# Hybrid attention, pooling and Hyena backbone on one core: a three-copy spectrum evacuation on ScalarE moved from ahead of the first norm's modulation to behind it

## The chip, the cores and the metric

The kernel runs on one core of one Trainium2 chip. Times are device microseconds (us) of one execution of the whole program. The engines are PE (TensorE, the matrix engine; PEld is its weight load), DVE (VectorE), ACT (ScalarE), POOL (GpSimd) and SP (SyncE, which here issues DMAs). Each engine runs its own instructions in order, and the engines wait for one another on semaphores.

## The reference, cut to what matters

Two layers work on 256 latent and 256 context tokens of width 1024. The kernel's opening, all that the change touches, computes the modulated norm of layer 0, its input projection, and the spectra of the Hyena filters:

```python
hl = modulate(rms_norm(xl, norm1_g[l]), ml[:, :, 0], ml[:, :, 1])
hc = modulate(rms_norm(xc, norm1_g[l]), mc[:, :, 0], mc[:, :, 1])
pl = hl @ w_in
...
hh = jnp.sin(fr * (z @ w1.astype(f32) + b1.astype(f32)))
hh = jnp.sin(fr * (hh @ w2.astype(f32) + b2.astype(f32)))
hh = (hh @ w3.astype(f32)).reshape(n, HY_ORDER, 2, BRANCH_WIDTH)
hh = hh * jnp.exp(-t * deltas)[:, None, None, :]
...
return jnp.fft.rfft(buf, axis=0)
```

The filter has two orders (HY_ORDER = 2), and each needs its own spectrum. What follows in each layer (attention, pooling, the long convolutions that read the spectra, the merge, the experts) isn't changed.

## The kernel before, in words

All activations are kept with features on the partitions: the 1024 features are eight blocks of 128 (k = 0 to 7), and a block of both token streams is one tile of 128x512. Matmuls of the projection run in three products of split operands: a weight tile w is split into w_hi (ACT, L1864) and w_lo = w - w_hi (POOL, L833), an activation block h into h_hi (ACT, `lead_h`, L1805) and h_lo = h - h_hi (DVE, `trail_h`, L2254), and PE adds h_hi with w_hi (L1020), h_hi with w_lo (L1021) and h_lo with w_hi (L1022).

**The opening norm.** DVE and ACT pass each block k between them. DVE scales the block by the inverse root (L2241), ACT modulates its latent half (L1790, in `norm_act_scale`) and DVE its context half (L2246), ACT writes h_hi of the whole block (L1805), and DVE writes h_lo (L2254). DVE's order is hand-written: the scaling runs one block ahead of the context half, and h_lo trails by three blocks (k-3).

**The filter spectra.** PE makes the filter's taps in the time domain (`filters`, L1070), DVE multiplies them by the decay and forms sums and differences (`taps`, L2310 to L2321), and PE transforms the sums (`spectra_a`, L1079 and L1082) and the differences (`spectra_b`, L1092 and L1097). Both halves of a spectrum land in PSUM banks 2 and 3 and are copied out by ACT: `spectrum_a` (L1829, L1830) and `spectrum_b` (L1835, L1836, and one row of the Nyquist bank 4, L1838). Four banks serve each `filters` call, and three of them are banks 2, 3 and 4 for both orders: `fbank = [[bank[i] for i in (2, 3, 4, x)] for x in (0, 5)]`. So the taps of order 1 may be written only once the spectrum of order 0 has been copied out. PE waits for that in `filters(l, 1)`:

```python
if o:
    pe.wait_ge(m_tk[l], 3 * l + 1)
    pe.wait_ge(f_a[l], 6 * l + 4)
```

In layer 0, `f_a` is raised by the two sines, by `spectrum_a` and by the last copy of `spectrum_b`: that is the fourth.

**The order on PE.** The opening's matmuls are in one written order: the rest of the modulation products and `spectra_b(0, 0)`, then `filters(0, 1)`, then the projection. The projection's first two tiles (g = 0 and 1) go abreast, block by block, as h_lo of each block comes (a wait on `h_l` for each k); tile g = 2 follows, then `spectra_a(0, 1)`, tile 3, `spectra_b(0, 1)`, and on. ABREAST is 2 in layer 0. A tile is 24 matmuls of 512 columns, and tiles 0 and 1 together are 48.

**The order on ACT.** After the sines, the root and `spectrum_a(0, 0)`, ACT copies the modulation rows out (L1819), writes w_hi of tiles 0 and 1 (`lead_in`, L1864), does `spectrum_b(0, 0)`, then `norm_act_scale(0, ...)`, then w_hi of tile 2 and the first evacuations of the convolution (L1889). In DVE's order, `gate_scales(0, 0)` (L2327 to L2333) and `taps(0, 1)` come behind the norm, and the convolution's taps (L2366, L2368) behind those.

**The weights.** SP streams w_in in pieces of 1 MB, two tiles each, through a ring of three slots (RS = 3), and w_hi and w_lo have four slots (WS = 4), filled two tiles ahead (AHEAD = 2).

Of the kernel before, what the change touches and what calls it, by code (L numbers as in the profile page):

```python
# [120 lines left out]
def build(nc, a, out):  # L121
    ctx = ExitStack()
    with ctx:
# [361 lines left out]
        def mod_of(l, i, n, s):  # L485

            return mods[:, i:i + n, s] if l == 0 else mods_next[:, MOD_T * s + i:MOD_T * s + i + n]
# [71 lines left out]


        split_c = [kind in ("in", "out") or kind == "merge" and i % 3 != 1 for kind, _, i in order]

        def half_at(l, q):
# [1196 lines left out]
        def _(act):  # L1760
# [13 lines left out]
            def norm_act_root(inst, cols, nstream, first=0):  # L1774
                for k in range(first, DK):
                    norm_square(inst, cols, nstream, k)
                act.wait_ge(n_a, inst + 1)
                A(nrm[:, 2, 0:cols], nrm[:, 0, 0:cols], ACT.Abs_reciprocal_sqrt).then_inc(n_s, 1)

            def norm_act_scale(inst, cols, nstream):  # L1780
                hT = hTs[inst]
                for k in range(DK):
                    act.wait_ge(n_x, inst * DK + k + 1)
                    if inst == 4:
                        A(hT[:, k, 0:cols], hT[:, k, 0:cols], ACT.Identity, scale=fin_g[:, k:k + 1]).then_inc(n_h, 1)
                        continue
                    w = inst % 2
                    if w == 0:
                        v = hT[:, k, 0:SEQ]
                        A(v, v, ACT.Identity, scale=gs[:, 0, k, 0:1], bias=mod_of(inst // 2, k, 1, 0)  # L1790
                          ).then_inc(n_h, 1)
                        if k:
                            lead_h(inst, k - 1)
                        continue

                    v = hT[:, k, 0:SEQ]
                    A(v, v, ACT.Identity, scale=gs[:, w, k, 0:1],
                      bias=mod_of(inst // 2, 3 * w * DK + k, 1, 0)).then_inc(n_h, 1)
                if inst in (0, 2):
                    lead_h(inst, DK - 1)  # L1800

            def lead_h(inst, k):
                act.wait_ge(n_h, inst * DK + k + 1)
                act.wait_ge(n_c[0], inst * DK + k + 1)
                A(h_hi[:, k, :], hTs[inst][:, k, :], ACT.Copy).then_inc(h_h, 1)  # L1805
# [26 lines left out]
            def spectrum_b(l, o):  # L1832

                act.wait_ge(f_p[l], 8 * l + 5 + 3 * o)
                A(spec[:, o, 2, :], bank[2][:, :], ACT.Copy).then_inc(act_c, 1)  # L1835
                A(spec[:, o, 3, :], bank[3][:, :], ACT.Copy)  # L1836
                act.wait_ge(act_c, 2 * l + o + 1)
                A(spec[0:1, o, 2, :], bank[4][0:1, :], ACT.Copy).then_inc(f_a[l], 1)  # L1838
# [13 lines left out]
            for l in range(DEPTH):  # L1852
# [20 lines left out]
                    lead_in(q)  # L1873
                if l:
                    norm_act_root(2 * l, NT, 2)
                else:
                    spectrum_b(l, 0)
                act.wait_ge(m_d[l], 2 * l + 1)
                norm_act_scale(2 * l, NT, 2)

                for g in range(12):
                    if g + AHEAD >= ABREAST[l]:
# [1167 lines left out]
```

## Time and profile before

| what | value |
|---|---|
| median of 3 runs | 1567.48 us (1567.27 to 1571.9) |
| the profiled execution's own time | 1569.26 us |
| its span in the trace | 1567.6 us |
| mean granted clock of TensorE, share of full | 0.973 |
| PE busy | 1471.8 us (94%) |
| DVE, ACT, POOL busy | 877.5, 632.7, 406.1 us |
| DMA | 362.78 MB, mean 231 GB/s |

The times are of whole executions; the profile is of one of them, and its clock starts at the span's start. Busy shares are averages over stages that have different limits, so the stage around the change is read from its own stretch of the trace. The granted clock is the share of full speed that TensorE was given: 1.00 is 2.4 GHz and 0.50 is 1.2 GHz.

### The profile page before, as it was taken

The numbers are of one execution on the slowest core, as the hardware profiler recorded it, in microseconds if no ns is written. First come the engines' busy times: TensorE is split into PE (matmuls) and PEld (weight loads), VectorE is DVE, ScalarE is ACT, GpSimd is POOL, SyncE is SP. The second block draws the span as 40 slices with busy tenths as digits, with TensorE's granted clock in tenths as the row PEclk, the third lists the DMA queues.
The fourth block names the chain that finished last, engine by engine and source line by source line (L and its number), as shares of the span: only waits on it lengthen the run. The fifth ranks groups of instructions, "written<-read, shape, count | busy, mean of one in ns | idle before, by whom it ended". The sixth has DMA issues, their size and how long they took to land.

```text
span 1567.6 us, 20695 instructions
## 1 busy us (share of the span) xinstructions
PE 1471.8 (94%) x8212; PEld 1086.9 (69%) x8212; DVE 877.5 (56%) x1266; ACT 632.7 (40%) x853; POOL 406.1 (26%) x367
## 2 busy tenths in 40 slices
PE   6999999899999997899999999999988997999997
PEld 2588788657777784678888874697868995445444
DVE  4725556774222347799999967664783566111112
ACT  2532222264222335477787755442264443010102
POOL 0446334201333440111101013473414661000000
PEclk9999999999999998899999999998999999999997
DMA  8423211376456573799999983252304766899993
GB/s 330 147 81 107 81 55 59 133 279 223 160 191 205 190 277 126 267 370 403 406 409 405 397 314 122 65 185 81 102 22 152 259 233 276 329 420 420 422 421 133
DMA packets 116898, 362.78 MB, mean 231 GB/s; under 512 B 7774, under 2 KB 73632, under 8 KB 85952
## 3 DMA queue, kind: packets, MB, share of 16 engines
q1 hardware_dynamic: 109296, 334.62, 56.5%
q0 software_dynamic: 7504, 26.81, 4.6%
q8 instruction: 67, 1.10, 0.3%
q14 instruction: 31, 0.25, 0.0%
HBM read 349.86 MB, written 11.53 MB: 231 GB/s over the span
## 4 chain that ended last, share of the span: by engine, by line
PE 49%; DVE 10%; issue 2%; ACT 1%; DMA 0%; POOL 0%; DVEq 0%; PEldq 0%; ACTq 0%
PE bank L1020 9%; PE bank L1021 9%; PE bank L1022 9%; PE bank L1540 7%; PE bank L1579 4%; PE bank L1493 2%; PE bank L1479 1%; PE bank L1549 1%; PE bank L1504 1%; PE bank L1097 1%; PE bank L1231 1%; PE bank L1606 1%; PE bank L1011 1%; PE bank L1607 1%; DVE mix L2403 0%
## 5 line engine op out<-in xcount | busy, mean ns | idle before, releaser
L833 POOL TENSOR_TENSOR w_lo<-ring,w_hi 128x256 fp32r<-128x256 f32 (+1 forms) x300 | 347.8, 1188 | 515.0 <-ACT w_hi L1864 515.0
L1020 PE MATMUL bank<-h_hi,w_hi 128*128 128x512 f32 (+1 forms) x768 | 272.1, 354 | 8.8 <-POOL w_lo L833 3.4
L1021 PE MATMUL bank<-h_hi,w_lo 128*128 128x512 f32 (+1 forms) x768 | 263.1, 343 | 0.0
L1022 PE MATMUL bank<-h_lo,w_hi 128*128 128x512 f32 (+1 forms) x768 | 263.0, 342 | 0.0
L1020 PEld LDWEIGHTS bank<-h_hi,w_hi 128*128 128x128 f32 x768 | 146.5, 191 | 41.1 <-issue 16.5
L1021 PEld LDWEIGHTS bank<-h_hi,w_lo 128*128 128x128 f32 x768 | 146.6, 191 | 16.8 <-issue 1.4
L1022 PEld LDWEIGHTS bank<-h_lo,w_hi 128*128 128x128 f32 x768 | 146.5, 191 | 16.8
L1020 PE MATMUL bank<-w_hi,h_hi 128*128 128x512 f32 (+1 forms) x384 | 141.8, 369 | 6.7 <-DVE h_lo L2785 3.1
L1864 ACT ACTIVATE w_hi<-ring 128x1024 fp32r<-128x1024 f32 x120 | 125.4, 1052 | 40.5 <-PE bank L1020 31.4
L1021 PE MATMUL bank<-w_hi,h_lo 128*128 128x512 f32 (+1 forms) x384 | 138.1, 360 | 0.0
L1022 PE MATMUL bank<-w_lo,h_hi 128*128 128x512 f32 (+1 forms) x384 | 137.7, 359 | 0.0
L2561 DVE SCALAR_TENSOR_TENSOR mix<-mix,bank 128x512 f32<-128x512 f32 (+1 forms) x48 | 26.5, 553 | 168.5 <-PE bank L1022 116.7
L1020 PEld LDWEIGHTS bank<-w_hi,h_hi 128*128 128x128 f32 x384 | 74.1, 193 | 17.7 <-issue 3.7
L2043 ACT ACTIVATE mix<-bank 128x256 f32<-128x256 f32 (+1 forms) x39 | 18.8, 481 | 165.9 <-PE bank L1022 164.2
L2617 DVE TENSOR_TENSOR w_lo<-ring,w_hi 128x2048 fp32r<-128x2048 f32 x32 | 73.3, 2292 | 17.4 <-ACT w_hi L2073 17.4
L1022 PEld LDWEIGHTS bank<-w_lo,h_hi 128*128 128x128 f32 x384 | 74.0, 193 | 10.8
L1021 PEld LDWEIGHTS bank<-w_hi,h_lo 128*128 128x128 f32 x384 | 74.1, 193 | 10.4 <-issue 0.5
L2617 DVE TENSOR_TENSOR w_lo<-mix,w_hi 128x2048 fp32r<-128x2048 f32 x32 | 73.1, 2284 | 2.3 <-ACT w_hi L2073 2.3
L2073 ACT ACTIVATE w_hi<-mix 128x2048 fp32r<-128x2048 f32 x32 | 61.4, 1918 | 22.1 <-PE bank L1022 22.1
L994 POOL TENSOR_SCALAR mix<-xT,fin_g 128x256 f32<-128x256 f32 x4 | 3.6, 919 | 253.8 <-DVE xT L2917 253.8
L2073 ACT ACTIVATE w_hi<-ring 128x2048 fp32r<-128x2048 f32 x32 | 61.2, 1915 | 19.3 <-PE bank L1022 19.3
L1540 PE MATMUL bank<-operands_plain,mix 128*64 128x512 f32 x248 | 63.9, 594 | 0.0
(367 smaller groups left out, 2865.6 us busy)
## 6 DMA issues: line engine op xcount, KB each, us to landing
ring<-in_w_in SPq DMA_DIRECT2D x52, 1024.0 KB, 5.0
mix<-in_w_gate_e SPq DMA_DIRECT2D x40, 1024.0 KB, 7.8
ring<-in_w_up_e SPq DMA_DIRECT2D x38, 1024.0 KB, 8.1
mix<-in_w_down_e SPq DMA_DIRECT2D x25, 1024.0 KB, 8.3
ring<-in_w_mod SPq DMA_DIRECT2D x24, 1024.0 KB, 6.0
ring<-in_w_down_e SPq DMA_DIRECT2D x23, 1024.0 KB, 7.5
mix<-in_w_mod SPq DMA_DIRECT2D x19, 1024.0 KB, 4.9
operands_plain<-in_w_up_e SPq DMA_DIRECT2D x16, 1024.0 KB, 12.3
```

The lines of the kernel that those rows point to most:

```text
L833: last = pool.tensor_tensor(w_lo[:, slot, k:k + n], rview(raw, 8)[:, k:k + n, x * P:(x + 1) * P], w_hi[:, slot, k:k + n].bitcast(F32), ALU ...
L1020: first = mm(dst, stat[0], mov[0], start=start, stop=False)
L1021: mm(dst, stat[1], mov[0], start=False, stop=False)
L1022: return first, mm(dst, stat[0], mov[1], start=False, stop=stop)
L1493: last = mm(bank[i][:, k * P:(k + 1) * P], htok[:, j, (4 * i + k) * P:(4 * i + k + 1) * P], hot_rows[l][e % 2][:, j, :], start=j == 0, sto ...
L1540: last = mm(dst[x * M:(x + 1) * M, :], heT[:, 0, 4 * h + k, x * M:(x + 1) * M], raw(l, c)[:, k * FF:(k + 1) * FF], start=h + k == 0, stop= ...
L1579: last = mm(y_bank[o][x * M:(x + 1) * M, :], hidT[:, 0, 2 * h + k, x * M:(x + 1) * M], raw(l, c)[:, k * D + o * 512:k * D + (o + 1) * 512] ...
L1864: A(w_hi[:, slot], rview(raw, 8)[:, :, x * P:(x + 1) * P], ACT.Copy).then_inc(w_h, 1)
L2043: A(gate_t[:, m % 2, 0:T], gate_v, ACT.Tanh, scale=0.5).then_inc(g_t[l], 1)
L2073: A(xhi[c % XH], raw(0, c), ACT.Copy).then_inc(x_wh, 1)
L2561: last = V.scalar_tensor_tensor(gated, gate_t[:, m % 2, 0:T], 1.0, bank[2 + m % 2][:, 0:T], ALU.add, ALU.mult)
L2617: V.tensor_tensor(xlo[c % XH], raw(0, c), xhi[c % XH].bitcast(F32), ALU.subtract).then_inc(x_wd, 1)
```

## The change

One call moves within ACT's order in layer 0: `spectrum_b(0, 0)`, three copies out of PSUM, stood ahead of the wait for the modulation values and of `norm_act_scale(0, ...)`, and stands behind them. Neither its copies nor its semaphores are changed, and no other engine's order is. In layer 1, ACT's order stays as it was.

```diff
                 if l:
                     norm_act_root(2 * l, NT, 2)
-                else:
-                    spectrum_b(l, 0)
                 act.wait_ge(m_d[l], 2 * l + 1)
                 norm_act_scale(2 * l, NT, 2)
+                if l == 0:
+                    spectrum_b(l, 0)
```

The moved function, which is not changed:

```python
def spectrum_b(l, o):
    act.wait_ge(f_p[l], 8 * l + 5 + 3 * o)
    A(spec[:, o, 2, :], bank[2][:, :], ACT.Copy).then_inc(act_c, 1)
    A(spec[:, o, 3, :], bank[3][:, :], ACT.Copy)
    act.wait_ge(act_c, 2 * l + o + 1)
    A(spec[0:1, o, 2, :], bank[4][0:1, :], ACT.Copy).then_inc(f_a[l], 1)
```

## Rows read from the trace of the kernel before

**Rows 1.** The page: busy time of each engine, and TensorE's granted clock in 40 slices

```profile
PE 1471.8 (94%) x8212; PEld 1086.9 (69%) x8212; DVE 877.5 (56%) x1266; ACT 632.7 (40%) x853; POOL 406.1 (26%) x367
...
PEclk9999999999999998899999999998999999999997
```

**Rows 2.** Busy time by stretch (columns in the first line)

```profile
core 0: us, PE busy (x) PEld busy (x) DVE busy (x) ACT busy (x) POOL busy (x), PEclk, DMA share, GB/s
...
50.70:54.60 3.90, 2.01 (x9) 0.78 (x8) 2.83 (x5) 3.84 (x8) 2.65 (x4) 1.00 0.06 11
54.60:66.30 11.70, 11.62 (x49) 8.85 (x50) 11.44 (x25) 7.61 (x14) 2.85 (x4) 1.00 0.26 89
...
66.30:160.00 93.70, 93.70 (x404) 73.76 (x403) 46.67 (x69) 26.85 (x33) 50.75 (x64) 1.00 0.27 90
```

**Rows 3.** PE in order of time: start, us, line, form, count, idle before

```profile
47.05 3.68 PE L1097 MATMUL bank<-mix,dft_f 128*128 128x512 f32 x8
52.45 1.99 PE L1070 MATMUL bank<-mix 64*128 64x512 f32 x8 [1.72 <-ACT mix L1838]
54.68 0.47 PE L1020 MATMUL bank<-h_hi,w_hi 128*128 128x512 f32 x1 [0.24 <-DVE h_lo L2254]
...
66.26 0.39 PE L1020 MATMUL bank<-h_hi,w_hi 128*128 128x512 f32 x1
...
71.70 3.60 PE L1079 MATMUL bank<-mix,dft_f 128*128 128x512 f32 x8
```

**Rows 4.** ACT in order of time

```profile
50.76 0.60 ACT L1835 ACTIVATE mix<-bank 128x512 f32<-128x512 f32 x1 [4.08 <-PE bank L1097]
...
51.73 0.57 ACT L1838 ACTIVATE mix<-bank 1x512 f32<-1x512 f32 x1
52.21 1.08 ACT L1790 ACTIVATE mix<-mix,mods,gs 128x256 f32<-128x256 f32 x2
...
61.06 0.63 ACT L1805 ACTIVATE h_hi<-mix 128x512 fp32r<-128x512 f32 x1 [0.19 <-DVE mix L2246]
61.60 1.04 ACT L1864 ACTIVATE w_hi<-ring 128x1024 fp32r<-128x1024 f32 x1
```

**Rows 5.** DVE in order of time

```profile
50.09 0.81 DVE L2246 TENSOR_SCALAR mix<-mix,gs,mods 128x256 f32<-128x256 f32 x1
50.82 1.21 DVE L2241 TENSOR_TENSOR mix<-xT,mix 128x512 f32<-128x512 f32 x1
51.95 0.81 DVE L2246 TENSOR_SCALAR mix<-mix,gs,mods 128x256 f32<-128x256 f32 x1
53.84 0.69 DVE L2254 TENSOR_TENSOR h_lo<-mix,h_hi 128x512 fp32r<-128x512 f32 x1 [1.07 <-ACT h_hi L1805]
54.45 0.69 DVE L2241 TENSOR_TENSOR mix<-xT,mix 128x512 f32<-128x512 f32 x1
...
63.59 2.48 DVE L2310 TENSOR_TENSOR mix<-bank,mix 128x512 f32<-128x512 f32 x4
...
72.94 0.73 DVE L2366 SCALAR_TENSOR_TENSOR mix<-bank,par,mix 128x510 f32<-128x510 f32 x1
```

**Rows 6.** POOL, its split of the first two weight tiles

```profile
45.82 7.53 POOL L833 TENSOR_TENSOR w_lo<-ring,w_hi 128x256 fp32r<-128x256 f32 x8 [45.25 <-ACT w_hi L1864]
```

**Rows 7.** PE behind two longer idle spells, in order of time

```profile
292.19 1.22 PE L1253 MATMUL bank<-mix,square 128*128 128x256 f32 x2 [4.97 <-DVE mix L2472]
...
651.99 0.76 PE L1020 MATMUL bank<-w_hi,h_hi 128*128 128x512 f32 x1 [3.08 <-DVE h_lo L2785]
```

**Rows 8.** Busy time and granted clock behind those spells (columns as in rows 2)

```profile
292.19:297.19 5.00, 5.00 (x16) 4.11 (x17) 3.80 (x9) 0.00 (x0) 0.00 (x0) 0.72 0.64 210
651.99:659.99 8.00, 8.00 (x25) 6.41 (x26) 5.61 (x4) 2.62 (x3) 2.91 (x1) 0.70 0.96 375
```

**Rows 9.** PE's longest waits of the whole run for DVE: us in total, times, longest

```profile
PE bank L1253 <- DVE mix L2472: 6.0, 2, 5.0
...
PE bank L1226 <- DVE mix L2417: 4.3, 2, 2.3
```

## The prediction

> **What bounds the kernel now.** I read the page first. PE is busy for 94% of the span, and its clock is at full almost throughout [rows 1]. That is an average, so next come the stretches. From 66.3 to 160 us PE is busy for the whole 93.7 us at full clock while DVE works 46.7 of them [rows 2]: once the projection runs, PE is the bound and the others keep up. Whatever delays PE's arrival there is paid in full. Just before, PE is busy for only 2.01 us of the 3.90 between 50.7 and 54.6. The order of PE says why [rows 3]: the spectrum products of order 0 (L1097) end at 50.73, then PE idles 1.72 us for ACT's copy L1838, the last of spectrum_b, and at 52.45 come the eight filter products of order 1 (L1070). The projection starts at 54.68 when the first h_lo is there.
>
> So one wait has two sides. The norm stands behind spectrum_b on ACT, and DVE idles 1.07 us for the first h_hi [rows 5]: that the change removes. But PE, too, stands behind spectrum_b, with filters(0, 1) ahead of the projection in its one written order. From 54.60 to 66.30 PE multiplies blocks as the norm delivers them: it is busy 11.62 of 11.70 us and reaches tile 2 at 66.26 [rows 2, 3]. That overlap of norm and projection hangs on spectrum_b being early.
>
> **The change part by part.** It removes and adds no instruction, nor a DMA. It moves three ACT copies behind sixteen ACT operations (eight L1790, eight L1805).
>
> *The norm's start.* ACT no longer holds it. But the norm doesn't gain what ACT gains, since DVE did its own work until its wait: a context half at 51.95 and, behind that, h_lo of block 0. The instruction after such a context half starts 0.73 us after it (50.09 to 50.82 [rows 5]), so h_lo of block 0 starts at 52.68 and not at 53.84. It now falls beside POOL, whose split of the first weight tiles runs to 53.35 [rows 6]. Beside POOL the 128x512 scaling takes 1.21 us, and h_lo of block 0 without it 0.69 [rows 5]. So the operation behind it, at 54.45 before, comes between 52.68 + 0.61 + 0.52 = 53.81 (0.61 is the present step from 53.84 to 54.45, 0.52 the difference of the two durations) and 54.45. I take 53.80: 0.65 us gained; the ends are 0 and 1.07. A loss is excluded, as DVE waits for less than before. From there on DVE is busy without a break (11.44 of 11.70 us, [rows 2]), so the gain stays 0.65 and doesn't grow. The Trainium skill (SBUF — State Buffer, "Who interferes with whom") says that a DVE instruction with two SBUF inputs contends with a GpSimd one that reads SBUF; the 1.21 against 0.69 us agree. By that section's rule that a blocked instruction waits for a whole one of the other engine, the delay would be one POOL operation, 7.53/8 = 0.94 us, in place of 0.52, and the gain an estimated 0.2.
>
> *spectrum_b behind the norm.* ACT's last h_hi starts at 61.06 and the next ACT operation 0.54 us later, at 61.60 [rows 4]. Less 0.65, spectrum_b starts at 60.95. Its copies take from 50.76 to 52.30 (51.73 + 0.57), 1.54 us, and PE started 0.15 us later, at 52.45 [rows 3, 4]. So filters(0, 1) starts at 60.95 + 1.54 + 0.15 = 62.64, which is 10.2 us later than before.
>
> *PE behind it.* The eight filter products take 1.99 us, of which 0.16 lies beside the next matmul (a projection matmul lasts 0.39 and the next starts 0.23 behind it: 24 of them fill 66.26 to 71.70, 5.44 us [rows 3]): 1.83, to 64.47. All blocks of h are there by then, so tiles 0 and 1 run without a gap: 2 x 5.44 = 10.88 us, to 75.35 at full clock. Before, this point was 66.26. So far that is 9.1 us.
>
> *The clock.* PE now idles from 50.73 to 62.64, 11.9 us. The trace of before has no such spell at this place. The nearest: behind idle spells of 4.97 and 3.08 us [rows 7] the granted clock averaged 0.72 over 5 us and 0.70 over 8 us [rows 8], which is 0.5 for a while and 1.0 after. Lost is the missing share by the length: 0.28 x 5 = 1.4 and 0.30 x 8 = 2.4 us. After the spell of 1.72 us at 50.73 the clock stayed 1.00 [rows 2]. I take 1.8, as the new spell is longer than both; the ends are 0 and 2.4. In sum PE reaches tile 2 at 75.35 + 1.8 = 77.15, against 66.26: **10.9 us later**. The Trainium skill (TensorE: Matmul & The Clock Gate, "What's actually happening") reports 6, 11 or 14 matmuls at the lower clock for one and the same kernel; by that, with 0.23 us lost by each (the distance of two matmuls at full clock, doubled at half), the term would be an estimated 1.4 to 3.2 us in place of 1.4 to 2.4.
>
> *What else is queued behind spectrum_b.* ACT's w_hi of tile 2 moves from 61.60 to about 62.5, and POOL's w_lo of it, 0.94 us by four operations [rows 6] at most, is ready by 67.4; PE needs it at 77.15, so it costs nothing. If PE were not late, it would have been needed at 66.26 and would cost about 1 us: its cover is the delay itself. DVE's taps of order 1 (63.59, [rows 5]) wait for the filter products and start near 66.2; they held DVE until 72.94, so they end near 75.5, before the first projection tiles are complete. Also covered. SP's loads of w_in follow the ring, which follows the splits: the queue isn't passed by anything moved, and DMA is at 0.27 of its share there [rows 2]. spectrum data is first read in the long convolution, much later.
>
> *Downstream.* PE is the bound to 160 us. So 10.9 us is passed on. Made against the profiled execution: 1569.26 + 10.9 = 1580.2. That execution is 1.8 above the median of the runs (1567.48), so the median becomes 1578.4.
>
> **The rivals.** A measurement of this kernel tells about 0.3%, 4.7 us, from no change.
>
> 1. *DVE takes it back (not slower).* PE later waits for DVE, 5.0 us at one place (L1253) and 2.3 at another (L1226) [rows 9]. If DVE's chains that end these waits didn't move with PE, the waits would absorb 7.3 us, and 10.9 - 7.3 = 3.6 us would be left: 1571.1, within 0.3%. It decides if DVE is the late one before 160 us. For it: DVE was late at the first convolution taps, 72.94, and is early after the change. Against: DVE is idle half of the time from 66.3 to 160 [rows 2], so it had caught up and works to PE's pace. Chance 0.04.
>
> 2. *The wait doesn't bind (not slower).* If PE's filter products didn't have to wait, only the 0.65 us of the norm would be left, a gain: 1566.8. The 1.72 us that PE idled for L1838 [rows 3] and the written wait speak against it; this is also the case that the change isn't in the built order. Chance 0.02.
>
> 3. *The clock holds.* The mechanism is right, but the clock doesn't fall or is back at once: 9.1 us, 1576.6. Against it are both spells of rows 7. Chance 0.06.
>
> 4. *The late start breaks something more.* ACT, DVE and POOL start the convolution from other positions and one new wait of 2 to 4 us comes up, or a later spell turns to the lower clock and loses up to 2.4 us: about 1581.5. Nothing in the stretches points at it. Chance 0.08.
>
> **How the numbers follow.** The forecast has 0.80: 10.9 us. Its own bounds: the norm's gain of 1.07 in place of 0.65, with a clock loss of 1.4, gives 10.1; no gain and 2.4 gives 12.2. That is 1577.6 to 1579.7. The range takes in rival 3 and most of rival 4, and the scatter of the runs, of which one in three stood 4 us above the others: 1574.5 to 1582. Rivals 1 and 2 stay out. Slower by over 0.3%: 0.80 + 0.06 + 0.08 = 0.94, less 0.01 for scatter, 0.93; within: 0.05; faster: 0.02.
>
> **What would show it.** In the changed profile: DVE's wait of 1.07 us for h_hi is gone; L1838 ends near 62.5 and L1070 starts near 62.6, with some 11.9 us of PE idle ahead, put down to ACT L1838; the granted clock behind it is 0.5 for a few us; the 48 matmuls of tiles 0 and 1 follow without waits for h_lo; tile 2 starts near 77.2; from there PE is as dense as before, and each later stage is shifted by about 11 us. I am wrong if L1070 starts before 60 us, if the shift at 160 us is not that at tile 2, or if the waits at L1226 and L1253 shrink by several us.

## The result and the profile after

The changed kernel took 1578.12 us (median of 6 runs, 1576.35 to 1580.45) against 1567.49 for the kernel before (6 runs, 1567.23 to 1571.9): 10.6 us more, 0.7% by the medians; the ratio of the series is given as 1.0062 (95% interval 1.0048 to 1.0075, that is 7.5 to 11.8 us). In two later series, each beside runs of the kernel before, the unaltered changed kernel stood at 1.0066 (1.0046 to 1.0086) and 1.0064 (1.0048 to 1.0079). It is slower: of its 18 executions the fastest took 1576.04 us, and the slowest of the kernel before in any series 1574.56.

PE in order of time in the changed kernel (start, us, line, form, count, idle before), the stretch of [rows 3]:

```profile
43.19 3.68 PE L1097 MATMUL bank<-mix,dft_f 128*128 128x512 f32 x8
...
58.76 3.79 PE L1070 MATMUL bank<-mix 64*128 64x512 f32 x8 [11.89 <-ACT mix L1838]
62.48 0.79 PE L1020 MATMUL bank<-h_hi,w_hi 128*128 128x512 f32 x1
...
73.79 0.39 PE L1020 MATMUL bank<-h_hi,w_hi 128*128 128x512 f32 x1
...
79.23 1.02 PE L1079 MATMUL bank<-mix,dft_f 128*128 128x512 f32 x2
```

The wait for ACT's L1838 has grown from 1.72 to 11.89 us. The filter products behind it take 3.79 us in place of 1.99, and tile 2 (it starts one tile, 5.44 us, ahead of the L1079 at 79.23, so with the matmul at 73.79) comes 26.92 us after the end of L1097 (46.87); before, it was 66.26 - 50.73 = 15.53 us [rows 3]. The difference is 11.39 us. This stretch, from the end of L1097 to tile 2, is the measure that the experiments below use. No h_lo wait ends a gap in it any more: all blocks were ready.

ACT in the same stretch, the counterpart of [rows 4]: the copies now come behind the last h_hi.

```profile
56.56 0.63 ACT L1805 ACTIVATE h_hi<-mix 128x512 fp32r<-128x512 f32 x1 [0.19 <-DVE mix L2246]
57.09 0.58 ACT L1835 ACTIVATE mix<-bank 128x512 f32<-128x512 f32 x1
57.57 0.59 ACT L1836 ACTIVATE mix<-bank 128x512 f32<-128x512 f32 x1
58.05 0.57 ACT L1838 ACTIVATE mix<-bank 1x512 f32<-1x512 f32 x1
58.52 1.04 ACT L1864 ACTIVATE w_hi<-ring 128x1024 fp32r<-128x1024 f32 x1
```

DVE there, the counterpart of [rows 5]:

```profile
48.09 0.81 DVE L2246 TENSOR_SCALAR mix<-mix,gs,mods 128x256 f32<-128x256 f32 x1
48.82 1.21 DVE L2254 TENSOR_TENSOR h_lo<-mix,h_hi 128x512 fp32r<-128x512 f32 x1
49.95 0.68 DVE L2241 TENSOR_TENSOR mix<-xT,mix 128x512 f32<-128x512 f32 x1
...
62.64 2.48 DVE L2310 TENSOR_TENSOR mix<-bank,mix 128x512 f32<-128x512 f32 x4 [3.81 <-issue]
...
74.12 0.75 DVE L2366 SCALAR_TENSOR_TENSOR mix<-bank,par,mix 128x510 f32<-128x510 f32 x1 [3.44 <-ACT mix L1889]
```

The wait of 1.07 us for the first h_hi is gone, as the change meant it to be. DVE comes to the end of the norm sooner, and then idles 3.81 us until the filter products are there and 3.44 us for the first convolution tile: it has become early, and that is worth nothing.

There is one trap: the span grew only from 1567.6 to 1574.5 us, 6.9 us, where the medians say 10.6. The two profiled executions differ ahead of the change, too: L1097 starts at 43.19 us and not at 47.05. Two groups of matmuls ahead of it, where the orders of both kernels are the same, took 5.23 and 3.70 us in place of the following in the kernel before:

```profile
12.50 6.68 PE L1004 MATMUL bank<-mix,square 128*128 128x512 f32 x8 [6.78 <-ACT mix L1772]
...
34.80 5.78 PE L1079 MATMUL bank<-mix,dft_f 128*128 128x512 f32 x8
```

For the second, the granted clock was 0.50 in the kernel before, from 33 to 39 us, and 1.00 in the changed one. For the first, the trace gives a clock of 1.00 in both, so what made the difference isn't shown. The opening scatters by as much in one and the same kernel: in the two profiles of one kernel below, s4 and s10, L1097 starts at 43.60 and at 47.51 us, and the L1079 ahead of it takes 3.70 and 5.80. Here the opening is 3.86 us faster, and 11.39 - 3.86 = 7.5 us is the shift at 168 us (L1226 at 176.03 in place of 168.50). The waits of [rows 7] stand at 299.05 and 658.98 us, 6.9 and 7.0 us later, and are as long as before:

```profile
299.05 1.22 PE L1253 MATMUL bank<-mix,square 128*128 128x256 f32 x2 [4.96 <-DVE mix L2472]
...
658.98 0.77 PE L1020 MATMUL bank<-w_hi,h_hi 128*128 128x512 f32 x1 [3.08 <-DVE h_lo L2785]
```

Nearly all of the 0.7 us between the shift at 168 us and that at 299 went behind L1226, in the clock. PE waits there for the same 2.27 us in both kernels, and the granted clock over the 4 us behind it was 0.57 in the kernel before and 1.00 in the changed one (first the kernel before, then the changed kernel):

```profile
168.50 1.74 PE L1226 MATMUL bank<-square,mix 128*128 128x128 f32 x8 [2.27 <-DVE mix L2417]
...
169.90 0.78 PE L1020 MATMUL bank<-h_hi,w_hi 128*128 128x512 f32 x1
```

```profile
176.03 1.06 PE L1226 MATMUL bank<-square,mix 128*128 128x128 f32 x8 [2.27 <-DVE mix L2417]
...
176.85 0.48 PE L1020 MATMUL bank<-h_hi,w_hi 128*128 128x512 f32 x1
```

The change didn't bring this gain: in s1, the same kernel, L1226 took 1.36 us and the matmuls behind it were slow again.

No wait downstream shrank to take the delay back. From tile 2 to the end of the span are 1501.3 us before, and 1500.7, 1502.7 and 1500.9 in the three profiles of the changed kernel (here, s1 and s8); a gain of under 1 us there can't be told from the scatter. Busy time by stretch, moved by 7 us, says the same (changed kernel, then the kernel before; columns as in [rows 2]): from 160 us on PE's busy time differs by under 1 us in each, and the granted clock is equal.

```profile
167.00:407.00 240.00, 227.19 (x1412) 170.62 (x1411) 144.27 (x266) 88.43 (x185) 62.19 (x82) 0.99 0.40 140
407.00:907.00 500.00, 481.35 (x2366) 377.19 (x2365) 330.56 (x344) 273.69 (x261) 109.36 (x122) 0.98 0.77 294
```

```profile
160.00:400.00 240.00, 227.94 (x1408) 171.28 (x1407) 143.44 (x265) 88.25 (x184) 62.17 (x82) 0.99 0.40 140
400.00:900.00 500.00, 481.55 (x2367) 377.33 (x2366) 330.83 (x344) 273.94 (x261) 109.63 (x122) 0.98 0.77 295
```

### The profile page after: what moved, and what is told of

It reads as the page before. It is cut to its first block, busy times and chain, and to the rows that moved or that the text cites. A ratio compares the mean times of both kernels' runs of the same rounds, so it can differ in the third digit from the quotient of the medians.

```text
span 1574.5 us, 20695 instructions
## 1 busy us (share of the span) xinstructions
PE 1467.5 (93%) x8212; PEld 1085.0 (69%) x8212; DVE 879.0 (56%) x1266; ACT 633.4 (40%) x853; POOL 402.0 (26%) x367
## 4 chain that ended last, share of the span: by engine, by line
PE 49%; DVE 10%; issue 2%; ACT 1%; DMA 0%; POOL 0%; DVEq 0%; PEldq 0%; ACTq 0%
PE bank L1020 9%; PE bank L1022 9%; PE bank L1021 9%; PE bank L1540 7%; PE bank L1579 4%; PE bank L1493 2%; PE bank L1479 1%; PE bank L1549 1%; PE bank L1504 1%; PE bank L1097 1%; PE bank L1231 1%; PE bank L1606 1%; PE bank L1011 1%; PE bank L1607 1%; DVE mix L2403 0%
## 5 line engine op out<-in xcount | busy, mean ns | idle before, releaser
L833 POOL TENSOR_TENSOR w_lo<-ring,w_hi 128x256 fp32r<-128x256 f32 (+1 forms) x300 | 344.3, 1177 | 524.9 <-ACT w_hi L1864 524.9
L1021 PEld LDWEIGHTS bank<-w_hi,h_lo 128*128 128x128 f32 x384 | 74.1, 193 | 10.5 <-issue 0.5
```

The costliest lines, as they stand in the source:

```text
L833: last = pool.tensor_tensor(w_lo[:, slot, k:k + n], rview(raw, 8)[:, k:k + n, x * P:(x + 1) * P], w_hi[:, slot, k:k + n].bitcast(F32), ALU ...
L1021: mm(dst, stat[1], mov[0], start=False, stop=False)
```

## The experiments

The theory: PE's filter products of order 1 stand ahead of the projection in PE's order and wait for spectrum_b; when spectrum_b goes behind the norm, the projection can no longer run beside the norm. The rivals are that most of it is the clock that falls in the idle time, that something else behind spectrum_b on ACT holds PE, and that the loss isn't there in every execution. Three series were run, and each kernel is compared with the median of the kernel before in its own series: 1568.68 us (s1 to s4), 1567.77 (s5 to s8) and 1568.30 (s9, s10).

**s1_after_again and s8_after_third: the changed kernel unaltered**, as the measure of the first and second series.

> The changed kernel unaltered, as the measure for the other runs of this series. Theory (PE's filter products of order 1 stand ahead of the projection and wait for spectrum_b, so the overlap of norm and projection is lost): 10 to 11 us over the kernel before. In the profile, the stretch from the end of L1097 to the start of tile 2 is 26.9 us (30.60 less 3.68 in the first profile of the change) against 15.5 before. Rival (the opening is slower only in some executions): under 5 us over before.

> The changed kernel unaltered, as the measure for the other runs of this series: 10 to 12 us over the kernel before, and in the profile 26.9 us from the end of L1097 to the start of tile 2 (15.5 before).

1580.12 us, 11.4 over before, and 1577.65 us, 9.9 over before. The stretch to tile 2 was 27.64 us (47.58 to 75.22) in the one and 26.31 (47.84 to 74.15) in the other; PE idled 11.88 us in both. So what differs between executions is not the wait but what comes behind it, 1.3 us, and that is the clock (below). The rival of a loss in some executions alone falls.

**s3_filters_behind_tiles: ACT's order as changed, PE's filter products moved, too.**

```diff
             mods_and_filters(0, range(1, DK))
-            filters(0, 1)
...
-                for _ in zip(*(proj_steps(g) for g in range(ABREAST[l]))):
-                    pass
+                for k, _ in enumerate(zip(*(proj_steps(g) for g in range(ABREAST[l])))):
+                    if l == 0 and k == DK - 2:
+                        filters(0, 1)
```

> The changed ACT order, but PE's filters(0, 1) stand between blocks 6 and 7 of tiles 0 and 1 and not ahead of them. Theory (the price is PE's written order): PE multiplies blocks as they come, nearly all 10 to 11 us come back; left is that the 1.8 us of filter products are no longer done while PE waits for the first h_lo, so 1 us over before, up to 4 if the clock falls in the idle spell of about 3 us ahead of block 0. Rival (ACT's later spectrum, or the later tile 2 weights behind it, hold PE in another way): within 2 us of s1.

1570.18 us, 1.5 over before by the medians (ratio 1.0005, 0.9994 to 1.0016, so not told from before). PE in order of time:

```profile
43.80 3.68 PE L1097 MATMUL bank<-mix,dft_f 128*128 128x512 f32 x8
50.25 0.77 PE L1020 MATMUL bank<-h_hi,w_hi 128*128 128x512 f32 x1 [2.77 <-DVE h_lo L2254]
...
61.34 1.99 PE L1070 MATMUL bank<-mix 64*128 64x512 f32 x8
...
64.75 0.39 PE L1020 MATMUL bank<-h_hi,w_hi 128*128 128x512 f32 x1
```

The projection starts 2.77 us after L1097, when the first h_lo is there, L1070 waits for nothing, and the stretch to tile 2 is 64.75 - 47.48 = 17.27 us, 1.7 over before. The clock fell here, too: 0.63 over the 4 us behind the idle time, 1.5 us lost. ACT's order is that of the changed kernel, and nearly all of the loss is gone: it isn't ACT, nor the later weights of tile 2, but the place of the filter products on PE.

**s6_before_all_h_first: the overlap alone taken from the kernel before.**

```diff
-                            pe.wait_ge(h_l, 2 * DK * l + k + 1)
+                            pe.wait_ge(h_l, 2 * DK * l + (k + 1 if l else DK))
```

> The kernel before, ACT's order untouched and spectrum_b ahead of the norm, but PE starts tiles 0 and 1 only when all eight blocks of h_lo are there. This takes away the overlap alone. Theory (the lost overlap is the price, and nothing on ACT): L1070 1.7 us after the end of L1097, then PE idles some 8.3 us, tile 2 comes 7.4 us later than before at full clock, 8.8 to 9.8 with the clock: 9 us over before. Rival (the price is in what stands behind spectrum_b on ACT): within 2 us of before.

1576.62 us, 8.9 over before (1.0051, 1.0034 to 1.0069). The profiled execution was the slowest of the six, 1580.84. spectrum_b is early and PE waits for it 1.72 us, as before; the cost comes all the same. From the start of L1070 to tile 2 are 24.30 us, 13.81 before.

```profile
51.01 1.99 PE L1070 MATMUL bank<-mix 64*128 64x512 f32 x8 [1.72 <-ACT mix L1838]
61.47 0.77 PE L1020 MATMUL bank<-h_hi,w_hi 128*128 128x512 f32 x1 [8.47 <-DVE h_lo L2254]
...
75.31 0.39 PE L1020 MATMUL bank<-h_hi,w_hi 128*128 128x512 f32 x1
```

In this profile that stretch is 10.5 us longer than before, over the 8.8 to 9.8 that were expected: the 48 matmuls took 13.84 us and not 10.88, and the granted clock was 0.62 over the 8 us behind the idle time, 3.0 us lost.

**s5_behind_block4: spectrum_b in the middle of the norm.**

```diff
                         if k:
                             lead_h(inst, k - 1)
+                        if inst == 0 and k == 4:
+                            spectrum_b(0, 0)
                         continue
...
-                if l == 0:
-                    spectrum_b(l, 0)
```

> spectrum_b stands inside the norm, behind ACT's work on blocks 0 to 4 (five modulations, four h_hi). Theory (the delay of the filter products is passed to tile 2 in full): L1070 starts 6.5 us after the end of L1097 in place of 1.7, tile 2 comes 19.2 us after it at full clock in place of 15.5; with 1.4 to 2.4 us for the clock 5 to 6 us over before. Rival (PE makes good a delay of some us, since it waits for blocks anyway): under 2 us over before. Rival (any place behind the first blocks costs it all): 9 us or more.

1573.26 us, 5.5 over before (1.0034, 1.0022 to 1.0047). L1070 started 6.49 us after the end of L1097 and took 3.78 us, and the stretch to tile 2 was 69.20 - 47.40 = 21.80 us, 6.3 over before.

```profile
53.89 3.78 PE L1070 MATMUL bank<-mix 64*128 64x512 f32 x8 [6.49 <-ACT mix L1840]
```

A part of the delay costs its part: L1070 is 4.8 us later than before, the clock lost 2.4 us (21.80 - 6.49 - 12.93, the last being this stretch at full clock, from s7 below), and PE made good 0.9.

**s2_clock_held and s7_clock_held_12: the idle time filled.** PE multiplies constants into a bank that nothing reads, so that the clock stays up. These kernels have work added that the computation doesn't need.

```diff
             mods_and_filters(0, range(1, DK))
+            keep_busy(6, 24)
             filters(0, 1)
```

> The changed kernel with 24 idle-filling matmuls (into a bank that nothing reads, their results are not used) on PE between spectra_b(0, 0) and filters(0, 1), some 10.4 us of the 11.9 us in which PE idles. Theory: the clock is 1.00 from L1070 on, L1070 takes 2.0 us and not 3.8, and the time is 1.4 to 2.4 us under s1, 8 to 9.5 over before; the larger part of the loss stays, as it is lost overlap. Rival (the clock explains most of it): 5 us or more under s1. Rival (the clock costs nothing here): the time of s1.

1585.75 us, 5.6 over s1: none of the three cases. The filling was too long. Each call came out as two records, 48 in 20.76 us, and they ran past the wait:

```profile
48.84 20.76 PE L1011 MATMUL bank<-square 128*128 128x512 f32 x48
69.54 1.99 PE L1070 MATMUL bank<-mix 64*128 64x512 f32 x8
```

L1070 starts 20.5 us after the end of L1097 (49.01), 8.6 later than in s1, and tile 2 comes 33.46 us after it, 5.8 later than in s1; the rest is the clock that was held. So a delay of L1070 costs, whatever causes it, but the clock's price can't be read from this run alone. (The expectation of s7 gives 10.1 us for that delay. That compares start times of two profiles; measured from the end of L1097 it is 8.6.) With 12 calls:

> The changed kernel with 12 idle-filling calls. In s2 each call came out as two records of 0.43 us, 20.8 us for 24 calls, and pushed the filter products 10.1 us further than in s1; 12 calls fill 10.4 us of the 11.9 us in which PE idles. Theory: L1070 starts 11.9 us after the end of L1097, as in s8, takes 2.0 us, and the stretch to tile 2 is 24.6 to 24.8 us in place of 26.9: the time is 1.4 to 2.4 us under s8, and 8 to 10 us over before. Rival (the clock explains most of the loss): 5 us or more under s8. Rival (the clock costs nothing): the time of s8.

1575.55 us (1.0046, 1.0029 to 1.0064), 2.1 under s8 and 7.8 over before. The intervals of s7 and s8 overlap, so the times alone don't show that holding the clock gains; the profile has to carry it. First s7, then s8:

```profile
61.74 1.99 PE L1070 MATMUL bank<-mix 64*128 64x512 f32 x8 [1.62 <-ACT mix L1839]
63.66 0.50 PE L1020 MATMUL bank<-h_hi,w_hi 128*128 128x512 f32 x1
...
74.67 0.39 PE L1020 MATMUL bank<-h_hi,w_hi 128*128 128x512 f32 x1
```

```profile
59.72 3.48 PE L1070 MATMUL bank<-mix 64*128 64x512 f32 x8 [11.88 <-ACT mix L1838]
63.13 0.50 PE L1020 MATMUL bank<-h_hi,w_hi 128*128 128x512 f32 x1
...
74.15 0.39 PE L1020 MATMUL bank<-h_hi,w_hi 128*128 128x512 f32 x1
```

With the clock held, L1070 to tile 2 takes 12.93 us, in s2 as well; in the three profiles of the changed kernel it takes 15.03, 15.76 and 14.43. The clock costs 2.1, 2.8 and 1.5 us of the 11 to 12 that the stretch to tile 2 is longer; the stretch to tile 2, 24.85 us in s7, is still 9.3 us over before. The rival that the clock is most of it falls.

**s4_behind_block1, s10 and s9: where spectrum_b costs nothing.** The same edit as in s5, with k == 1 (s4, s10) and k == 2 (s9).

> spectrum_b stands inside the norm, behind ACT's work on blocks 0 and 1 (two modulations and the first h_hi), which falls into the time in which ACT waits for L1097 anyway. Theory: L1070 starts 1.7 us after the end of L1097, as before; DVE's wait of 1.07 us for the first h_hi is gone; tile 2 comes 0.3 to 0.6 us earlier than before: the time of before, less up to 0.6 us, which the timing hardly tells. Rival (any norm work ahead of spectrum_b costs): 1 us or more over before.

> The kernel of s4 once more, to see on which side of before it stands. In s4 the start of the filter products to tile 2 took 12.94 us, 13.81 before. Theory: 0.9 us under before, as that stretch says (0.06%); with the scatter of single runs of some 2 us either side this is at the edge of what five rounds tell. Rival: the 0.9 us are lost again downstream, the time of before.

> spectrum_b one block later than in s10, behind ACT's work on blocks 0 to 2. Theory: it no longer fits into ACT's wait for L1097 whole, L1070 starts 2.5 us after the end of L1097 in place of 1.7, tile 2 about 15.2 us after it: 0.3 us under before, 0.6 over s10, not told apart by the times but by the profile.

| kernel | time, us | ratio to before (95%) | L1070 after the end of L1097, us | stretch to tile 2, us |
|---|---|---|---|---|
| before, in the four series | 1567.49 to 1568.68 | | 1.72 | 15.53 |
| s4, behind block 1 | 1567.53 | 0.9993 (0.9980 to 1.0006) | 1.72 | 14.66 |
| s10, the same again | 1566.19 | 0.9988 (0.9975 to 1.0001) | 1.72 | 14.95 |
| s9, behind block 2 | 1567.48 | 0.9994 (0.9980 to 1.0008) | 2.49 | 15.42 |
| s5, behind block 4 | 1573.26 | 1.0034 (1.0022 to 1.0047) | 6.49 | 21.80 |
| changed kernel | 1578.12 | 1.0062 (1.0048 to 1.0075) | 11.89 | 26.92 |

ACT in s4 shows why the place behind block 1 is free: two modulations and the first h_hi lie in the time in which ACT waits for L1097, and 2.67 us of that wait are still left.

```profile
44.60 0.60 ACT L1790 ACTIVATE mix<-mix,mods,gs 128x256 f32<-128x256 f32 x1 [0.47 <-DVE mix L2241]
45.39 0.63 ACT L1807 ACTIVATE h_hi<-mix 128x512 fp32r<-128x512 f32 x1 [0.19 <-DVE mix L2246]
48.70 0.60 ACT L1837 ACTIVATE mix<-bank 128x512 f32<-128x512 f32 x1 [2.67 <-PE bank L1097]
```

Its stretch is 0.6 to 0.9 us shorter than before, and its two medians are 1.2 and 2.1 us under before. Both intervals still hold 1, so it isn't shown to be faster; it is no slower, and it has what the change was to bring. s9 came 0.1 us under before in the profile where 0.3 was expected, and its time can't be told from before either. It shows how much delay PE can make good. Its L1070 starts 0.77 us later than before, yet tile 2 doesn't come later: L1070 to tile 2 takes 12.93 us, as in s7, where PE waits for no h_lo, and before it took 13.81. So with the norm started sooner 13.81 - 12.93 = 0.9 us of delay is free, and what goes beyond it is paid. For the changed kernel that gives 10.17 - 0.88 + 2.10 (the clock) = 11.39 us, which is its stretch.

## Why the prediction was right

The forecast was 1578.4 us and 10.9 us of delay; measured were 1578.12 and 10.6. By its steps:

- **The norm's start.** DVE's wait of 1.07 us was to go and 0.65 us to be gained by it. From the context half at 48.09 to the last group of h_lo at 56.38 are 8.29 us, 8.93 before (51.95 to 60.88): 0.64. The first h_lo took 1.21 us beside POOL and the operation behind it came 1.13 us after its start, as summed. The alternative of the Trainium skill (SBUF — State Buffer, "Who interferes with whom"), a wait for a whole GpSimd operation, would have made that step about 1.55 us; that two such instructions contend agrees with the row, but the size here is 0.52 us. POOL was slower, too: its split took 0.94 us an operation beside DVE (7.49 us for eight, from 42.00 us) and 0.69 later (2.77 us for four, from 59.64).
- **spectrum_b behind the norm.** PE's idle time was to be 11.9 us; it was 11.89, 11.88 and 11.88. Absolute times were off by the 3.9 us that the opening was faster in the first profile, so L1838 ended at 58.62 and not near 62.5.
- **PE behind it.** 12.71 us at full clock were expected from L1070 to tile 2; s7, s2 and s9 had 12.93.
- **The clock.** This term was right in kind and too small in its upper end: 1.8 us, at most 2.4, against 2.1, 2.8 and 1.5, and 3.0 in s6. The granted clock was 0.73, 0.63 and 0.81 over the 8 us behind L1070's start in the three profiles. The two spells of before from which it was read were shorter, but the loss didn't follow the length: 3.0 us behind 8.47 us of idle time in s6, 2.4 behind 6.49 in s5, and 1.5 to 2.8 behind 11.9. One kernel's executions differ by 1.3 us. The Trainium skill (TensorE: Matmul & The Clock Gate, "What's actually happening") says that the number of matmuls at the lower clock varies between runs of one kernel; the traces agree, L1070 taking 3.79, 3.79 and 3.48 us, and the projection's first matmul 0.79 us in two and 0.50 in one.
- **What else is queued.** POOL's w_lo of tile 2 was ready at 62.41, 11.4 us before PE needed it. The prediction added that it would cost about 1 us if PE weren't late. That was too much: in s3, where PE isn't late, w_lo was ready at 63.04 us and PE came to tile 2 at 64.75 without a wait, as POOL's four operations took 2.79 us and not up to 3.76. DVE's taps of order 1 began with the filter products and ended before the first convolution tile; that DVE then waited 3.44 us shows that cover. Without POOL beside them they took 8.04 us (62.64 to 70.68), before 9.42 (63.59 to 73.01).
- **Downstream.** The waits at L1226 and L1253 kept their 2.3 and 5.0 us. Rival 1 (DVE takes it back) and rival 2 (the wait doesn't bind) are refuted by the profile. Rival 3 (the clock holds) is refuted: it fell in all three profiles. Of rival 4, a new wait of 2 to 4 us, there is no trace; one of 0.77 us for ACT (L1914, at 179.27 us) stands where PE came to it sooner, at full clock, and PE is earlier behind it all the same.

The mechanism and the larger terms came out as written, but that the time was hit so closely was luck in part: 0.3 us is less than the 1.3 us by which the stretch differs between executions of one kernel, and the three series gave 10.6, 11.4 and 9.9 us. In each, the medians lie 0.7 to 0.9 us under the stretch of the profiled execution; whether that is scatter or a small gain downstream stays open.

That the cause is PE's order was argued in the prediction and is now shown from three sides: moving the filter products away gives it back (s3), taking the overlap away by other means costs nearly as much (s6, 8.9 us), and a move behind five of the eight blocks costs half (s5).

## What to carry to other kernels

A copy out of PSUM is due when the next writer of its bank is next in PE's order, not when its data is read: before moving an evacuation, look what PE has queued behind the reuse of the bank. Here three copies, 1.5 us in all, held up 48 matmuls that have nothing to do with them. When two chains compete for an engine, look for the time in which it waits for one of them anyway, and put the other's first pieces there: two or three blocks ahead of spectrum_b cost nothing, five cost 5.5 us, all eight 10.6.

## What the runs showed of the hardware

A matmul of plain f32 operands with 128 by 128 weights and 512 columns came out as two records of 0.43 us, so 24 calls took 20.76 us. By the same count the eight L1070 of a row are the four products that `filters` writes, one for each of its banks. Whether the clock fell in an idle spell of PE didn't follow its length alone: behind 2.27 us ahead of L1226 it was 0.57 over 4 us in the kernel before and 1.00 in the changed one, and behind 2.49 us (s9) it was 1.00, behind 2.77 us (s3) 0.63. And the opening of one and the same kernel took 3.9 us more up to L1097 in one execution than in another (s10 and s4), 2.1 of them in the L1079 products (5.80 and 3.70 us), with a granted clock of 0.50 from 33.4 to 39.4 us in s10: a difference of two spans of single profiles isn't the difference of two kernels.
